# Transposes of the input rows in two halves of 64 rows that alternate between two PSUM banks

## The edit

Each tile is turned in sixteen transposes of 64 rows x 128 columns (eight slices of the depth, two halves of the rows). Half 0 goes to the first bank and half 1 to the second, and the two alternate. Each bank then holds 64 tokens of all eight slices, and the copies put its columns into runs of 64 in the turned parts, whose layout stays. Both banks are complete only with the last two transposes.

```diff
+        def half_of(xT, n, b):
+            return xT[:, n % 2, :].rearrange("p (k a i) -> p a k i", k=KD, a=2)[:, b]
...
-                for b in range(2):
-                    for j in range(4):
-                        k = 4 * b + j
-                        ins = pe.transpose(pX[b][:, j * P:(j + 1) * P], x_sb[:, n % 2, k:D:KD], ident[:])
-                    ins.then_inc(s_xt, 1)
+                for k in range(KD):
+                    for b in range(2):
+                        half = slice(b * P // 2, (b + 1) * P // 2)
+                        ins = pe.transpose(pX[b][:, k * P // 2:(k + 1) * P // 2], x_sb[half, n % 2, k:D:KD],
+                                           ident[half, half])
+                        if k == KD - 1:
+                            ins.then_inc(s_xt, 1)
...
-                    nc.scalar.copy(xT_hi[:, n % 2, b * 512:(b + 1) * 512], pX[b][:]).then_inc(s_hi, 1)
+                    nc.scalar.copy(half_of(xT_hi, n, b), pX[b][:].rearrange("p (k i) -> p k i", k=KD)).then_inc(s_hi, 1)
...
-                    cols = slice(b * 512, (b + 1) * 512)
                     dve.wait_ge(s_hi, 2 * n + b + 1)
-                    nc.vector.tensor_tensor(xT_lo[:, n % 2, cols], pX[b][:], xT_hi[:, n % 2, cols].bitcast(F32),
-                                            ALU.subtract).then_inc(s_lo, 1)
+                    nc.vector.tensor_tensor(half_of(xT_lo, n, b), pX[b][:].rearrange("p (k i) -> p k i", k=KD),
+                                            half_of(xT_hi, n, b).bitcast(F32), ALU.subtract).then_inc(s_lo, 1)
```

## The program it belongs to

```python
h = _rmsnorm(x, g_mix)
proj = jnp.einsum('bsd,de->bse', h, w_in)          # w_in: 1024 x 2496
rq, rk, rv, rg, cq, ckv, kr = jnp.split(proj, cuts, axis=-1)
```

## The kernel as it stood

| | |
|---|---|
| time, median of 3 | 1586.59 us (1586.55 to 1587.39) |
| the profiled execution | 1582.4 us, span 1580.9 us |
| PE busy | 1437.3 us, 91% |
| DVE busy | 1096.7 us, 69% |
| ACT busy | 874.7 us, 55% |
| mean granted TensorE clock | 0.964 |

### One profiled run, no edit

The page is one execution under the profiler, slowest core; times in us unless marked ns, Lnnn a source line. Parts: engine busy times, 40 slices in busy tenths (PEclk is TensorE's granted clock), DMA queues, the critical chain, the costliest instruction groups (busy, mean ns, idle before and its releaser), DMA issues.

```text
span 1580.9 us, 22962 instructions
## 1 busy us (share of the span) xinstructions
PE 1437.3 (91%) x8096; PEld 1197.5 (76%) x8096; DVE 1096.7 (69%) x1648; ACT 874.7 (55%) x1150; POOL 293.8 (19%) x270
## 2 busy tenths in 40 slices
PE   5999999999957899996999959999999999999992
PEld 4888888888846687775788857788777777877771
DVE  5666765434435666665366669888888888888887
ACT  6434434433435555544344446777777777777765
POOL 0000111111113000000022231532222212322331
PEclk9999999999978999999999979999999999999996
DMA  7232422222122100011555437999999999999997
GB/s 238 87 99 98 135 84 73 89 72 77 48 69 74 41 27 27 27 41 47 173 201 213 170 128 271 383 381 379 377 380 386 385 380 375 386 378 375 385 350 280
DMA packets 79179, 323.69 MB, mean 205 GB/s; under 512 B 13574, under 2 KB 23814, under 8 KB 54530
## 3 DMA queue, kind: packets, MB, share of 16 engines
q1 hardware_dynamic: 62418, 274.63, 46.3%
q0 software_dynamic: 16688, 48.10, 9.9%
HBM read 279.62 MB, written 51.80 MB: 210 GB/s over the span
## 4 chain that ended last, share of the span: by engine, by line
DMA 21%; PE 13%; DVE 10%; issue 5%; ACT 2%; DVEq 0%; ACTq 0%; SPq 0%; POOLq 0%; POOL 0%
DMA plain<-in_w_down 19%; DVE split L1716 8%; PE acc L96 4%; PE acc L98 4%; PE acc L97 4%; PE acc L1912 1%; ACT split L2417 1%; DVE plain L2527 1%; PE acc L1903 1%; ACT shared L1710 1%; DMA s_x_mid<-plain 1%; DMA plain<-s_h_rows,plain 1%; DMA plain<-s_x_mid 0%; DVE shared L1716 0%; PE acc L2325 0%
## 5 line engine op out<-in xcount | busy, mean ns | idle before, releaser
L1710 ACT CAST shared<-plain 128x2048 fp32r<-128x2048 f32 x192 | 365.3, 1915 | 104.4 <-DMA plain<-in_w_up 70.6
L96 PE MATMUL acc<-shared,split 128*128 128x512 f32 x960 | 385.8, 402 | 16.9 <-DVE split L1969 9.7
L98 PE MATMUL acc<-shared,split 128*128 128x512 f32 x960 | 377.0, 393 | 0.0
L1716 DVE TENSOR_TENSOR split<-plain,shared 128x2048 fp32r<-128x2048 f32 x128 | 286.9, 2282 | 0.0
L96 PEld LDWEIGHTS acc<-shared,split 128*128 128x128 f32 x960 | 182.4, 190 | 54.5 <-DVE split L1969 9.9
L98 PEld LDWEIGHTS acc<-shared,split 128*128 128x128 f32 x960 | 181.7, 189 | 39.3
L97 PE MATMUL acc<-split 128*128 128x512 f32 x512 | 200.2, 391 | 0.0
L96 PE MATMUL a_p<-shared,a_xT_hi 128*128 128x512 f32 (+1 forms) x480 | 193.0, 402 | 4.3 <-DVE a_w_lo L690 3.3
L98 PE MATMUL a_p<-shared,a_xT_lo 128*128 128x512 f32 (+1 forms) x480 | 186.1, 388 | 0.0
L97 PE MATMUL acc<-shared,split 128*128 128x512 f32 x448 | 176.3, 394 | 0.0
L1716 DVE TENSOR_TENSOR shared<-plain,shared 128x2048 fp32r<-128x2048 f32 x64 | 145.9, 2281 | 3.9 <-ACT shared L1710 3.9
(11 more groups left out here) (348 smaller groups left out, 2513.2 us busy)
## 6 DMA issues: line engine op xcount, KB each, us to landing
plain<-in_w_gate SPq DMA_DIRECT2D x64, 1024.0 KB
plain<-in_w_up SPq DMA_DIRECT2D x64, 1024.0 KB
plain<-in_w_down SPq DMA_DIRECT2D x64, 1024.0 KB, 10.7
a_x_sb<-in_x SPq DMA_DIRECT2D x24, 512.0 KB, 4.1
s_mid<-a_kv SPq DMA_DIRECT2D x12, 512.0 KB, 2.9
a_kv<-s_mid SPq DMA_DIRECT2D x12, 512.0 KB
plain<-s_mixT SPq DMA_DIRECT2D x12, 512.0 KB, 7.1
plain<-in_x SPq DMA_DIRECT2D x12, 512.0 KB, 3.8
```

What stands on the lines that cost most here:

```text
L96: pe.matmul(out, st_hi, mv_hi, start=first, stop=False)
L98: return pe.matmul(out, st_lo, mv_hi, start=False, stop=last)
L1710: eng.copy(self.w_hi[j // 2][:, cols], self.source(j, moved)).then_inc(self.s_whi[j], 1)
L1716: eng.tensor_tensor(self.w_lo[j // 2][:, cols], self.source(j, moved), self.w_hi[j // 2][:, cols].bitcast(F32), ALU.subtract).then_inc(sel ...
```

## On the chip

New time over old: 1.002, so close to no change.

The changed kernel takes 1590.17 us, median (1587.54 to 1594.75), against 1586.8 us measured beside it: a ratio of 1.002, 95% interval 1.0011 to 1.003, so 1.7 to 4.8 us slower, 3.4 by the medians. The ratio is that of the fast runs: one of the 16 runs of the kernel before took 3191.48 us, the other fifteen 1585.18 to 1590.45. The profiled execution took 1587.54 us with a span of 1586.0 us, at a mean granted clock of 0.962 (0.964 before).

The account below looks back on a forecast made before the run. TensorE was taken as the bound, so 24 transpose groups at 0.17 to 0.30 us extra each gave 4 to 7 us; taking 5.5 gave 1592 us, slower by 0.35%, range 1582 to 1596.

Parts of the forecast that it names:

- TensorE sets the pace in both passes: Busy for 149.56 of 150 us in the first pass and all 228 in the second, so transpose time goes straight through.
- The load of 128 stationary columns sets the pace: In the transposes, each instruction still loads 128 stationary columns at 0.11 us, so halving the moving columns gains nothing.
- The router's 0.106 us per start: Router matmuls move only 36 columns yet start 0.106 us apart; taken as support for a load pace of 0.11 us.
- The two halves overlap: Instructions on two row halves overlap, as in the scores, whose sixteen of 64 rows start 0.059 us apart.
- 0.30 us per group, by the scores' example: Each of 24 transpose groups goes from 0.88 us to the scores' 1.18, partly for changing between full and halved rows.
- the late second matmul behind (0.10 us): Behind the old group of eight, the next matmul start took 0.32 us where 0.23 is usual, counted as 0.09 extra.
- 4 to 7 us in sum, 5.5 taken: Over 24 groups: 7 us at 0.30 each, 4 us at 0.17 with a pace of 0.05; slower had chance 0.58.
- The way to the other side: Moving columns set the scores' pace, loads hide: sixteen starts 0.03 us apart, 0.22 less per group, 1581 us; faster 0.17.
- Bank 0 is full later: Bank 0 fills only with bank 1, some 0.4 us later; hidden by projections, except perhaps 0.4 us once at the start.

## Afterwards

### Why the prediction was right about the direction, and oversized

The kernel became slower, 1590.17 us against 1586.8 (ratio 1.0011 to 1.003), where 1592 was forecast. At 0.2% the result stands on the border between "slower" and "within 0.2%", which had chances of 0.58 and 0.25. The main cause is the passage of TensorE between matmuls on all 128 rows and the transposes on halved rows, at both ends of each group. Putting a single pair of half transposes ahead of the old eight lengthened a tile's period by 0.47 us in the first pass and 0.25 in the second, of which the pair's own pace is only 0.11. A lower clock alone does not explain the time: at a mean granted clock of 0.962 eight runs of the kernel before, timed with the experiments, took 1584.07 to 1586.79 us, and four of the changed one 1587.54 to 1589.57.

- **TensorE sets the pace in both passes.** Right in the steady part: it was busy for 149.90 of 150 us and for 228 of 228 after the change. The conclusion that all of it goes straight into the time failed. Per tile 0.33 us in the first pass and 0.12 in the second came on top, 5.0 us in 22 periods. But the first three groups vanish in waits for weights and tables, and between the passes a delay of 1.94 us shrinks to 0.20, because there ScalarE waits for a weight load and TensorE for what follows. In the one pair of traces 1.37 us were left at the end of the phase, with a table at the start landing 1.14 us earlier in the trace of the changed kernel. With the halves in the first pass alone, 2.31 us at its end became 1.07 at the beginning of the second.
- **The load of 128 stationary columns sets the pace, so halving the moving columns gains nothing.** Right. A pair of halves came every 110 to 113 ns, where a full transpose had come every 109; with the halves in two blocks, so that neighbours lie in the same rows, starts within a half were 110 to 113 ns apart and the kernel took 1599.23 us. The router's 0.106 us per start, from which the load's pace was taken, has a first distance of 32 ns in its mean; the others are 106 to 112 ns, which bears the 0.11 out. The Trainium skill's "TensorE: Matmul & The Clock Gate", LDWEIGHTS (loading the stationary operand), has the load's time go with the columns and not the rows, an estimate of 128 / 1.2 = 107 ns for 128. The trace agrees, with 109 to 113 ns.
- **The two halves overlap.** Right: they start 3 to 4 ns apart. Sixteen half transposes thus span 827 ns where eight full ones span 765, and there is nothing to win.
- **0.30 us per group, by the scores' example.** Near for the first pass: 0.33, of which 0.27 is at the ends (84 ns ahead, 186 behind). That is partly luck, as two slips nearly cancel: the scores' starts, 59 ns apart, were taken for the transposes, which came 55 apart (0.06 us less in sum), and the late second matmul behind (0.10 us) was counted for the old form alone. Too large for the second pass: 0.12. The scores follow full-row matmuls, while the transposes of the second pass follow the retention outputs, which use halved columns. A passage at the group's beginning was being paid there already: before the change the second transpose came 212 ns behind the first, where 110 to 114 is usual. So only the one at the end was new, 0.19 us, while the sixteen starts span 827 ns where the eight, with their passage, spanned 883. The forecast took one price for 24 groups; this is the term that was mis-sized.
- **4 to 7 us in sum, 5.5 taken.** Oversized. TensorE's periods carry 5.0 us, and 3.4 were measured (1.7 to 4.8); the waits above take up a part. How the rest reaches the end is not shown. In the one pair of traces the delay falls from 1.37 us at the end of the first phase to 0.11 at 481 us, where TensorE waits for GpSimd in both kernels. It is back at 1.74 us at 498 us, after eight transposes that took 1.94 us instead of 1.07 while the granted clock was 0.77 instead of 0.89 (490 to 505 us). It is 1.99 us when the experts begin, and 3.1 us more arise in them. How much of what arises in unchanged code belongs to the change is open, since 23 runs of the kernel before lie between 1581.22 and 1590.60 us. A larger delay does reach the end: with the halves in two blocks the first phase ended 12.2 us later, and the kernel took 13.1 us longer.
- **The way to the other side**, that the moving columns set the pace and sixteen starts come 0.03 us apart, for 1581 us: it did not happen. A pair took 110 to 113 ns, 0.055 us for each start.
- **Bank 0 is full later, and that costs nothing but perhaps at the very start.** Right. VectorE's wait for ScalarE's casts grew from 10.0 to 15.2 us in sum, and ScalarE's for the transposes from 71.2 to 77.1, but the first value copy came no later (24.15 us, 24.26 before).

### What to carry to other kernels

Splitting a transpose's rows in two only helps if the halves are shorter than the whole: here each half still loaded 128 columns, so a pair of halves took what one full transpose took. Ask, for each place where a few matmuls on part of the rows or columns stand in a stream of full ones, what runs before and behind them: a group became 0.33 us longer between full-row matmuls and 0.12 where the neighbour ahead was already a partial tile. Whether bringing such groups together saves these passages was not tried. Price such a term at every place where it stands, and look for waits behind it that it may shorten, before multiplying by the count. A single pair of traces does not tell where a difference of 0.2% arises: a wait swallowed nearly all of the delay here, and a stretch at a lower clock brought as much back.

### What the runs showed of the hardware that was not expected

- Where eight transposes of one half were followed by eight of the other, the starts in the middle came 55 ns apart: TensorE began the second block while some 0.3 us of the first were still to come, each going on at 110 ns, and the group became 0.51 us longer than with the halves in turn, where 0.7 to 0.8 had been expected.
- In a kernel that was 6.1 us later at the end of the first phase (one pair of half transposes ahead of each group), the unchanged code up to 780 us lost 3.9 us more, with a granted clock of 0.79 from 735 to 775 us where it had been 0.87. Whether the delay caused it was not tried; the span alone doesn't say what a change cost.
- A group of eight transposes in unchanged code took 1.07 us in the trace of the kernel before and 1.94 us in those of the changed kernel and of four variants of the two, some 37 us behind the end of the first phase. With the change the granted clock from 490 to 505 us was 0.77, before it 0.89; in both traces TensorE had waited 3.3 us for ScalarE just ahead.
